# Head of a two-layer diffusion backbone: split load of the first tile, a moved small load, and 48 unread matmuls

## The diff under test

The first tile of x is loaded in four parts of two slices each, with a semaphore each, and every reader waits for the part that it reads. The permutation matrix (`PTb`, for the rotary step) is issued by GpSimd after the four modulation loads and the constants in place of ahead of them. Behind the fourth modulation block TensorE runs 48 matmuls of 128 columns, ones times ones, into a PSUM bank that nothing reads before it is overwritten.

```diff
@@ make_plan
         if n in (1, 2):
             add("loadx", n)
+    add("warm", P.bank.next())
     G["tabslot"] = P.tabslot = P.free.pop(0)
     add("nmd", 0, tuple(range(8)))
@@ program
+    X0IN = [sig(f"x0_{i}_in", 16) for i in range(4)]
...
+    def x_ready(t, kc):
+
+        return (X0IN[kc // 2], 0) if t == 0 else (XIN[t], 0)
@@ pe_program
+            elif kind == "warm":
+                bk = a[0]
+                take(bk)
+                pe.wait_ge(CONS, "ones")
+                for i in range(48):
+                    mm(ps[:, bk, 0:128], onesb[:], onesb[:], start=True, stop=True)
@@ act_program (the same in dve_program and pool_program)
-                        act.wait_ge(XIN[t], 0)
+                        act.wait_ge(*x_ready(t, kc))
@@ pool_program
-            if kind == "front":
-                nc.gpsimd.dma_start(out=PTb[:], in_=d_PT[:, :]).then_inc(PTL.of(0), 16)
-
-            elif kind == "load":
+            if kind == "load":
...
                 nc.gpsimd.memset(ln16[:], LN16).then_inc(CONS.of("ln16"), 1)
+                nc.gpsimd.dma_start(out=PTb[:], in_=d_PT[:, :]).then_inc(PTL.of(0), 16)
@@ sp_program
-                dma(out=xT[:, 0], in_=d_xT[:, 0]).then_inc(XIN[0].of(0), 16)
+                for i in range(4):
+                    dma(out=xT[:, 0, 2 * i:2 * i + 2], in_=d_xT[:, 0, 2 * i:2 * i + 2]).then_inc(X0IN[i].of(0), 16)
```

More of the change, by code:

```diff
@@ L1399, in residual @@
             if prior is None:
-                dve.wait_ge(XIN[t], 0)
+                dve.wait_ge(*x_ready(t, oc))
             else:
@@ L1435, in dve_program @@
                     if sq_ready(0, 0, t, kc)[0] is NSQD:
-                        dve.wait_ge(XIN[t], 0)
+                        dve.wait_ge(*x_ready(t, kc))
                         tt(hT[:, kc, tsl(t)], xT[:, t, kc, :], xT[:, t, kc, :], ALU.mult).then_inc(NSQD.of((0, 0, t, kc)), 1)
@@ L1714, in pool_program @@
                     if sq_ready(0, 0, t, kc)[0] is NSQP:
-                        pool.wait_ge(XIN[t], 0)
+                        pool.wait_ge(*x_ready(t, kc))
                         tt(hT[:, kc, tsl(t)], xT[:, t, kc, :], xT[:, t, kc, :], ALU.mult).then_inc(NSQP.of((0, 0, t, kc)), 1)
```

## The program it belongs to

```python
def adaln_params(cond, w, b):
    m = (jax.nn.silu(cond) @ w + b)[:, None, :]
    return jnp.split(m, 6, axis=-1)       # shift1, scale1, gate1, shift2, scale2, gate2
...
hs = modulate(rms_norm(xs, norm_g[i, 0]), ms[0], ms[1])    # h * (1 + scale) + shift
qkv = h @ w_qkv
q = rms_norm(q, q_norm); k = rms_norm(k, k_norm)           # per head
q = axial_rope(q); k = axial_rope(k)                       # latent tokens
```

## Baseline

| what | before |
|---|---|
| time, median of 3 runs | 1292.14 us (1291.5 to 1321.63) |
| span of the profiled execution, slowest core | 1288.9 us |
| spans of the 8 cores | 1287.3 to 1288.9 us |
| TensorE matmul busy | 1189.8 us, 92% |
| VectorE, ScalarE, GpSimd busy | 58%, 41%, 18% |
| chain that ended last | PE 81%, DVE 7%, issue 5%, ACT 4%, DMA 2% |
| TensorE busy, 0 to 20 us and 20 to 40 us | 3.97 and 3.33 us |
| TensorE busy, 50 to 60 us | 9.80 us |

### Profiler output for the unedited kernel

One profiled execution on the slowest core, in us unless ns is written; L12 is line 12 of the kernel. 1 busy time (PEld: TensorE's weight loads), 2 busy tenths in 40 slices (PEclk: granted clock), 3 DMA queues, 4 the chain that ended last, 5 costly groups with the idle time before them and its releaser, 6 DMA issues.

```text
span 1288.9 us, 21776 instructions; the slowest of 8 cores (1287.3 to 1288.9 us)
## 1 busy us (share of the span) xinstructions
PE 1189.8 (92%) x7379; PEld 631.4 (49%) x7510; DVE 750.8 (58%) x1273; ACT 530.4 (41%) x779; POOL 231.1 (18%) x310
## 2 busy tenths in 40 slices
PE   1688888899999999999999999999999999999996
PEld 0243566654444444444456666655444444444444
DVE  3276454457566656664674637364676566655647
ACT  1466887847311221112664545544661211122133
POOL 3122232033000000000413232333410000000022
PEclk9999999999999999999999999999999999999999
DMA  9922534713754436465012322314237223231104
GB/s 178 225 45 37 96 70 72 125 33 61 149 91 78 73 66 113 82 106 93 16 34 42 74 66 51 84 33 90 43 66 129 47 54 56 43 66 33 33 13 184
DMA packets 20555, 98.20 MB, mean 76 GB/s; under 512 B 3168, under 2 KB 6368, under 8 KB 10848
## 3 DMA queue, kind: packets, MB, share of 16 engines
q0 software_dynamic: 11984, 79.21, 35.6%
q1 hardware_dynamic: 8464, 17.59, 4.1%
HBM read 160.26 MB, written 11.53 MB: 133 GB/s over the span
## 4 chain that ended last, share of the span: by engine, by line
PE 81%; DVE 7%; issue 5%; ACT 4%; DMA 2%; POOL 0%; DVEq 0%; ACTq 0%; SPq 0%; POOLq 0%
PE ps L989 26%; PE ps L1001 19%; PE ps L962 11%; PE ps L1015 6%; PE ps L925 3%; PE ps L902 2%; PE ps L856 2%; ACT arena L1134 2%; PE ps L1029 2%; PE ps L1041 2%; DVE xT L1382 2%; DVE arena L1374 2%; DMA wsl<-wqkv 2%; PE ps L1114 1%; DVE tmr L1374 1%
## 5 line engine op out<-in xcount | busy, mean ns | idle before, releaser
L1134 ACT ACTIVATE arena<-ps 128x512 f32<-128x512 f32 (+1 forms) x328 | 250.2, 773 | 481.6 <-PE ps L989 432.1
L989 PE MATMUL ps<-hT,wsl 128*128 128x512 bf16 x1503 | 335.5, 379 | 1.5
L1382 DVE SCALAR_TENSOR_TENSOR xT<-ps,modT,xT 128x512 f32<-128x512 f32 (+1 forms) x392 | 284.0, 737 | 82.2 <-PE ps L962 51.9
L1001 PE MATMUL ps<-arena,wsl 128*128 128x512 bf16 x1123 | 254.4, 378 | 1.1
L1374 DVE TENSOR_TENSOR arena<-arena 128x512 bf16<-128x512 f32 x192 | 131.9, 692 | 194.2 <-ACT arena L1134 194.2
L989 PEld LDWEIGHTS ps<-hT,wsl 128*128 128x128 bf16 x1536 | 148.3, 98 | 178.4
L1001 PEld LDWEIGHTS ps<-arena,wsl 128*128 128x128 bf16 x1152 | 106.6, 97 | 126.9
L962 PE MATMUL ps<-arena,wsl 128*128 128x512 bf16 (+1 forms) x628 | 126.7, 357 | 0.6
L808 PE MATMUL ps<-scT,wsl 128*128 128x2 bf16 x640 | 105.4, 165 | 4.1 <-DVE arena L1374 1.6
L1692 POOL DMA_DIRECT2D wsl<-w x32 | 17.1, 535 | 430.4 <-PE ps L989 174.2
L962 PEld LDWEIGHTS ps<-arena,wsl 128*128 128x128 bf16 x640 | 62.4, 98 | 60.3 <-issue 0.5
(11 more groups left out here) (136 smaller groups left out, 1190.1 us busy)
## 6 DMA issues: line engine op xcount, KB each, us to landing
wsl<-w POOLq DMA_DIRECT2D x32, 1024.0 KB, 10.2
wsl<-w_mod POOLq DMA_DIRECT2D x24, 1024.0 KB, 10.4
wsl<-wr POOLq DMA_DIRECT2D x8, 1024.0 KB, 10.2
xT<-xin POOLq DMA_DIRECT2D x2, 2048.0 KB, 31.8
yT<-xT SPq DMA_DIRECT2D x8, 512.0 KB, 2.9
wsl<-wqkv POOLq DMA_DIRECT2D x3, 1024.0 KB, 22.5
ns<-rsr SPq DMA_DIRECT2D x11, 256.0 KB, 2.9
xT<-xin SPq DMA_DIRECT2D x1, 2048.0 KB, 11.5
```

What stands on the lines that cost most here:

```text
L989: ins = mm(ps[:, bk, :], w8(("w1", l, g))[:, kc, oc * 128:(oc + 1) * 128], hT[:, kc, tsl(t)], start=kc == 0, stop=kc == 7)
L1001: ins = mm(ps[:, bk, :], w4(("w2", l, g))[:, kc, oc * 128:(oc + 1) * 128], h1[:, G["units", l, g, t], kc, :], start=kc == 0, stop=kc == 3)
L1134: return nc.scalar.activation(out=out, in_=in_, func=func, **kw)
L1382: return nc.vector.scalar_tensor_tensor(out=out, in0=in0, scalar=scalar, in1=in1, op0=op0, op1=op1)
```

## Timing with the edit

New time over old: 1.0052, so slower.

The kernel became slower: 1298.54 us median (1298.29 to 1298.94) against 1291.82 us for the kernel before beside it. The ratio is 1.0052, with a 95% interval of 1.0037 to 1.0067, so the change costs 4.8 to 8.7 us. In some executions one die runs at a lower granted clock and the whole takes longer: medians are over all executions, ratios leave these out.

What follows compares the result with a forecast made beforehand. The prediction took the kernel's head to be bound by its loads, then by TensorE's pace. Its sum: 1292.1 - 2.6 (48 matmuls) - 0.2 (moved permutation matrix) = 1289.3 us, range 1286 to 1293.

Steps and rivals of the forecast that it cites:

- The four loads of x shorten squares and sums; the projection waits for the weights, behind four modulation blocks: nothing.: At the head: four loads of x shorten squares and sums at 13 to 18 us; gain nothing.
- Moving the permutation matrix saves about 0.2 us.: At the head: the queue of modulation blocks and projection weights starts 0.69 us sooner; about 0.2 us saved.
- x in smaller pieces moves worse, 1294 us: At the head: x's 11.47 us grow by 40%, 4.6 us, loads behind land later; 1294 us; no chance given.
- The 48 matmuls fit the idle gap and bring the engine up: 2.6 us.: In TensorE's 4.99 us gap before the projection: 48 matmuls raise the clock, start at most 0.4 us late; 2.6 us saved.

## Afterwards

### Why the prediction was wrong

I forecast 1289.3 us, within 1286 to 1293, with the 48 matmuls worth 2.6 us, the moved matrix 0.2, and the split nothing. Measured were 1298.54 us, a ratio of 1.0052 (1.0037 to 1.0067).

The main cause is the split of x, together with the moved matrix: a packet of the split load carries 4 KB where one of a modulation block carries 8, and the two queues take turns packet by packet (75 packets and 0.30 MB of x to 72 packets and 0.59 MB of GpSimd's queue from 8 to 13 us). So x comes in at 33 us instead of 13, and GpSimd asks for the projection weights only at 42.4 us, after the DMA queue has run dry at 40 us. The projection starts 6.7 us later on average over the cores. With x in one load again, and all else as changed, the kernel took 1290.65 us.

- **"The four loads of x shorten squares and sums; the projection waits for the weights, behind four modulation blocks: nothing."** This is the step that failed. I took the projection's wait to be for its place behind the blocks alone, as if its weights always stood in the queue. The weights must be asked for first, by GpSimd, after its share of the squares and of the scaled x. Before, that request went out at 24.6 us, while the last block landed just before 39.64 us, and these 15 us of slack hid that the path of x leads to it. An x that came 20 us later used it up. With GpSimd's scalings given to VectorE, the request went out at 38.7 us and the ratio fell from 1.0052 to 1.0024 (1.0013 to 1.0034): about half the loss is GpSimd's order. The rest hangs, by the trace of that run, on TensorE's, whose sums over x stand ahead of its reading of the blocks (on two of the eight cores h came last instead); no run changed that order.
- **"Moving the permutation matrix saves about 0.2 us."** Wrong in kind. Its 128 small packets were not a burden but a shield: while they took the second queue's turns (18 to 17 packets of x from 9 to 10 us), x moved 16 KB at every one of its own. With the matrix put back and x still split, the kernel took 1293.13 us, ratio 1.0007. So the split costs about 2.6 us by itself (1293.13 less the 1290.50 of the 48 matmuls alone; the intervals of the two just touch), the moved matrix nothing that shows while x goes in one load (1290.65 against 1290.50), and the two together 8.0 us (1298.54 less 1290.50; 8.4 by the ratios 1.0052 and 0.9987). The remaining 5 to 6 us come only when both are there.
- **The rival I named was "x in smaller pieces moves worse, 1294 us".** Right place, wrong mechanism and size. The engines moved as much as before: counted at the source, where blocks are float32 and so twice what lands, 0.30 + 2 x 0.59 = 1.48 MB from 8 to 13 us, against 0.87 + 2 x 0.29 = 1.45. What fell is the share of x. In these 5 us the packets stand 72 to 75 between the queues, but x had 0.30 MB where it had 0.87. The number of loads is not it: four loads by partitions, 16 KB a packet, took 1290.84 us. The trace of the kernel before, with its equal turns from 9 to 10 us, allowed a sum that tells it: 512 packets of 4 KB against 512 of 8 KB, taken in turn, end near each other. They did, at 33.2 and about 39.1 us, x having had some 110 packets' start.
- **"The 48 matmuls fit the idle gap and bring the engine up: 2.6 us."** The mechanism was right, and the term was 1.1 us too large. With these matmuls alone, the first 16 projection matmuls took 3.6 us on average over the cores for 5.8 before, 2.2 us less, but the projection began 0.6 us later, at 45.7 us on average for 45.1. On five of the eight cores it followed the 48 with no wait for a load: on the slowest core they ended at 45.8 us. The next group came 1.5 us earlier, and the kernel took 1290.50 us, ratio 0.9987 (0.9977 to 0.9997). With the whole change they ended 6.0 to 9.3 us ahead of the projection over the cores. On the slowest the engine had fallen back: its granted clock reads 0.50 from 48 us on, after it had idled since 44.6 us, and the first 15 projection matmuls took 5.12 us. The Trainium skill, page "TensorE: Matmul & The Clock Gate", section "Part 1: The HAM clock gate (the "warmup" mystery)", calls the throttled state the default one that activity releases; both readings agree with it.

### What to carry to other kernels

Cutting a load along its contiguous run made its packets smaller here (4 KB for 16 KB), and since the queues take turns by packet, its share fell; cut by partitions, which left 16 KB a packet, the same four loads cost no time that showed. So count packets against what else is in flight.

Before calling a transfer off the path, find the instruction that asks for the next load and what stands ahead of it on its own engine: slack there hides a dependence until it is used up.

And a matmul burst meant to raise the clock must end where the real work begins, neither later nor long before.

### What was not expected of the hardware

- A load of 32 KB in rows of 256 B can decide how a 2 MB load beside it fares: x was in at 13.0 us with it ahead of the blocks, at 16.8 us with it behind them (one load each), and at 27.1 and 33.3 us in four parts.
- The granted clock of a window does not always tell the level: it reads 1.00 from 46 to 50 us in the kernel before, while TensorE's matmuls of 512 columns come 0.43 us apart, the lower of its two levels, 1.2 GHz. Where the engine had first been raised, as with the change, the fall shows in the column (1.00, 0.80, 0.50). The spacing of like instructions is the surer reading.
- With the change, cores 0, 2, 4 and 6 start the projection at 53.3 to 54.0 us and cores 1, 3, 5 and 7 at 49.3 to 51.1 us, though the two groups ask for the weights at 41.9 to 42.8 and at 40.9 to 42.2 us. The cause stays open.
